# Skip weights, decay factors and bias parts off VectorE, a new order around the first mixing, and an earlier release of one bank at the end

### What is the reference?

```
z = x @ w_in + b_in              # split: ssm input (512) | gMLP u,v (2*512) | gate_a | gate_b
A (S5): h_t = a h_{t-1} + B u_t  (complex, 32 groups x 64 states), y = Re(C h) + D u, gelu, GLU
B (gMLP): u_b, v_b = split(gelu(z_b));  v_b = layer_norm(v_b)
          s = tril(W_s[head]) v + b[head]  in chunks of 128 positions;  y_b = u_b * s
m  = sigmoid(gate_a)*(y_a W_pa) + sigmoid(gate_b)*(y_b W_pb)
x1 = LN1(alpha*x + m W_o + b_o)
x2 = LN2(alpha*x1 + relu(x1 W_up + b_up)^2 W_down + b_down + sigmoid(x1 W_pg + b_pg)*(p W_ple))
```

### What does the change do?

- **Bias.** VectorE makes the three bf16 parts only (4 operations, not 10); two small transfers on SP put parts 1 and 2 into rows 1 and 2 of `vbias`. SP waits for VectorE's mark ahead of them, PE waits for them ahead of the first `v_in`.
- **Decay factors.** The first column of RHO is zeroed once; ScalarE copies the rest per scan (`rho_out`, 4 times), and a scan waits for it at its first recurrence. Each scan has one generator step fewer.
- **Skip weights.** `skip` is gone. ScalarE makes a diagonal f32 tile `dg[q % 2]` (identity times D) with `diag(q)`, PE adds it to the bank with one f32 matmul per block (lhsT = identity), and `t_out` copies all 512 columns. `diag(q+2)` stands behind `t_out(q)`.
- **Order.** ScalarE's `lt_out` now stands ahead of `v_norm`. `u_in(14)` and `u_in(15)` leave the loop, use banks 3 and 2, and stand behind `mix(0, 0)`, each behind the evacuation of the v tile in that bank; `within(0)`, `within(1)` follow, then `mix(0, 1)`. GpSimd's load of `Wgb[0]` waits for `u_in(15)` too. VectorE does 3 + 3 steps of `s5b` ahead of and between heads 0 and 1, `v_sample` behind head 1, then 14 steps.
- **End.** `down_out(3, 0, 0)` stands ahead of the sample rows.

```diff
+U_BANK = [0, 1] * 7 + [3, 2]
...
+            sp.wait_ge(dve_done, at("dve", "vbias"))
+            for i in (1, 2):
+                sp.dma_start(out=vbias[i:i + 1, :], in_=vb3[i][i:i + 1, :]).then_inc(ld_vb, 16)
...
+            g.wait_ge(pe_done, at("pe", "u", 15))
             load(Wgb[0], "w_in", 2560, ld_wgb[0])
...
-                for i in range(3):
-                    cp(vb3[i], bc_v)
-                    if i < 2:
-                        tt(bc_v, bc_v, vb3[i], ALU.subtract)
-                yield
-                for i in range(3):
-                    tt(vb3[i], vb3[i], ident[0:3, i:i + 1].to_broadcast([3, 512]), ALU.mult)
-                tt(vb3[0], vb3[0], vb3[1], ALU.add)
-                tt(vbias, vb3[0], vb3[2], ALU.add)
+                cp(vbias, bc_v)
+                tt(bc_v, bc_v, vbias, ALU.subtract)
+                yield
+                cp(vb3[1], bc_v)
+                tt(vb3[2], bc_v, vb3[1], ALU.subtract)
                 dve.mark("vbias")
...
-                cp(RHO, qs(rho, qt).unsqueeze(2).to_broadcast([128, 4, 128]))
-                memset(RHO[:, :, 0:1], 0.0)
-                yield
...
+                v.wait_ge(act_done, at("act", "RHO", qt))
...
-            v_sample()
-            skip(0)
-            skip(1)
+            tick(s5b, 3)
             mix(0, 0)
             mix(0, 1)
-            skip(2)
-            skip(3)
+            tick(s5b, 3)
             mix(1, 0)
             mix(1, 1)
+            v_sample()
             join()
-            tick(s5b, 15 + 6)
+            tick(s5b, 14 + 6 - 6)
...
-            down_out(3, 0, 4)
-            ln2_stats(3, 4, 0)
-            down_out(3, 1, 4)
-            ln2_moments(3, 4)
             for c in range(4):
                 down_out(3, 0, c)
+                if c == 0:
+                    down_out(3, 0, 4)
+                    ln2_stats(3, 4, 0)
+                    down_out(3, 1, 4)
+                    ln2_moments(3, 4)
...
+            def diag(q):
+                func(dg[q % 2], ident, AF.Copy, scale=c_["dsk"][:, q:q + 1])
+                act.mark("dg", q)
+            def rho_out(qt):
+                if qt:
+                    s.wait_ge(dve_done, at("dve", "scan", qt - 1))
+                copy(RHO[:, :, 1:128], rho[:, 4 * qt:4 * qt + 4].unsqueeze(2).to_broadcast([128, 4, 127]))
+                act.mark("RHO", qt)
             def t_out(q):
                 s.wait_ge(pe_done, at("pe", "T", q))
-                copy(T[:, q % 4, 128:512], PS[BANK_T[q]][:, 128:512])
+                copy(T[:, q % 4, :], PS[BANK_T[q]])
                 act.mark("T", q)
+                if q < 14:
+                    diag(q + 2)
...
+                for q in TURN_AT.get(n, []):
+                    lt_out(q)
                 if n >= 7:
                     v_norm(n - 7)
-                for q in TURN_AT.get(n, []):
-                    lt_out(q)
...
             v_norm(15)
+            u_out(14)
+            u_out(15)
+            v_norm(16)
             t_out(0)
             t_out(1)
-            v_norm(16)
...
+                t.wait_ge(act_done, at("act", "dg", q))
+                i = mm(bank[:, 0:128], ident, dg[q % 2], False, True)
                 done(i, "T", q)
...
+            mix(0, 0)
+            t.wait_ge(act_done, at("act", "v", 15))
+            u_in(14)
+            t.wait_ge(act_done, at("act", "v", 16))
+            u_in(15)
             within(0)
             within(1)
-            mix(0, 0)
+            t.wait_ge(act_done, at("act", "u", 15))
             mix(0, 1)
```

More of the change, by code:

```diff
@@ L277, in build @@
     vhs = sb("vhs", here[0] - 2048, [16, 512], BF16)
+    dg = [sb(f"dg{i}", here[0] - 1024 + 512 * i, [128, 128]) for i in range(2)]
     h0 = nxt("h0", [128, 2, 16, 16])
@@ L334, in build @@
         ld_cst, ld_b1, ld_c1, ld_ws, ld_bs, ld_id, ld_idb, ld_v, ld_h0 = (sem("ld_" + x) for x in ("cst", "b1", "c1", "ws", "bs", "id", "idb", "v", "h0"))
+        ld_vb = sem("ld_vb")
         ld_bv, ld_bdn, ld_bpg, ld_wub2 = sem("ld_bv"), sem("ld_bdn"), sem("ld_bpg"), sem("ld_wub2")
@@ L733, in consts @@
                 memset(Hp[:, :, :, 0:1], 0.0)
+                memset(RHO[:, :, 0:1], 0.0)
                 yield
@@ L844, in scan @@
                     yield
+                dve.mark("scan", qt)
                 Wf = [qs(W[r], qt).rearrange("p q k -> p (q k)") for r in range(2)]
@@ L860, in scan @@
                 dve.mark("H", qt)
[L862 to L868, removed]
             def sums():
@@ L959, in _ @@
             mix(3, 0)
-            skip(4)
-            skip(5)
             mix(3, 1)
@@ L974, in _ @@
                         tick(s5b, 2)
-                    for q in G_WITHIN.get(i, []):
-                        skip(q)
                     tick(s5b, 4 if i else 2)
@@ L1385, in u_out @@
                 s.wait_ge(pe_done, at("pe", "u", q))
-                func(uS[:, q, 0:512], PS[q % 2], AF.Identity, bias=c_["b_u"][:, q:q + 1])
+                func(uS[:, q, 0:512], PS[U_BANK[q]], AF.Identity, bias=c_["b_u"][:, q:q + 1])
                 act.mark("u", q)
@@ L1405, in _ @@
             act.mark("Bb")
+            rho_out(0)
             for n in range(22):
-                if n < 16:
+                if n < 14:
                     u_out(n)
@@ L1426, in _ @@
                     widen_C(0, (n // 19,))
+                if n in (15, 16):
+                    diag(n - 15)
+                if n in (11, 20):
+                    rho_out(1 + n // 20)
             v_norm(15)
+            u_out(14)
+            u_out(15)
+            v_norm(16)
             t_out(0)
             t_out(1)
-            v_norm(16)
             t_out(2)
@@ L1445, in _ @@
             widen_C(1)
+            rho_out(3)
             t_out(4)
@@ L1582, in within @@
                     t.wait_ge(dve_done, at("dve", "sgs"))
+                    t.wait_ge(ld_id, 16)
                     t.wait_ge(act_done, at("act", "Bb"))
@@ L1599, in within @@
                     for r in range(2):
-                        i = mm(bank[32 * jj:32 * jj + 32, :], Bb[:, r, q, :], CAp[:, r, q4, 3 - jj:19 - jj, :].rearrange("p a b -> p (a b)"),
-                               r == 0, r == 1, (0, 32 * jj))
+                        mm(bank[32 * jj:32 * jj + 32, :], Bb[:, r, q, :], CAp[:, r, q4, 3 - jj:19 - jj, :].rearrange("p a b -> p (a b)"),
+                           r == 0, False, (0, 32 * jj))
+                t.wait_ge(act_done, at("act", "dg", q))
+                i = mm(bank[:, 0:128], ident, dg[q % 2], False, True)
                 done(i, "T", q)
@@ L1612, in y_in @@
                 t.wait_ge(act_done, at("act", "T", last))
-                t.wait_ge(dve_done, at("dve", "tskip", last))
                 if q < 8 and q4 >= 2:
@@ L1658, in _ @@
                         t.wait_ge(dve_done, at("dve", "vbias"))
+                        t.wait_ge(ld_vb, 32)
                         t.wait_ge(pool_done, at("pool", "ones"))
@@ L1669, in _ @@
                 if n == 17:
-                    t.wait_ge(act_done, at("act", "u", 14))
+                    t.wait_ge(act_done, at("act", "u", 12))
                     for qt in range(4):
```

4 lines of the change are left out of this document (1 added, 3 removed).

### Where does the old version spend its time?

One profiled execution on the slowest core, in us unless ns is written; L12 is line 12 of the kernel. 1 busy time (PEld: TensorE's weight loads), 2 busy tenths in 40 slices (PEclk: granted clock), 3 DMA queues, 4 the chain that ended last, 5 costly groups with the idle time before them and its releaser, 6 DMA issues.

```text
span 1036.7 us, 17998 instructions; the slowest of 8 cores (1024.4 to 1036.7 us)
## 1 busy us (share of the span) xinstructions
PE 949.3 (92%) x5778; PEld 487.3 (47%) x5778; DVE 683.7 (66%) x1119; ACT 310.2 (30%) x461; POOL 116.8 (11%) x191
## 2 busy tenths in 40 slices
PE   2699869789999999899999999999999999999986
PEld 0354435355445445644444444444444445765434
DVE  6888968892455656645773585754667864854575
ACT  4455656344432212333100233001331001542100
POOL 2006630000200020000100020200201100100002
PEclk9899989898999999999999999999999999999988
DMA  9919997103799996188353378133583333586202
GB/s 132 169 29 110 115 109 117 21 22 67 120 132 151 194 113 91 35 251 227 119 163 110 104 220 264 57 112 119 140 284 120 103 101 97 173 244 195 66 3 82
DMA packets 98849, 131.75 MB, mean 127 GB/s; under 512 B 7107, under 2 KB 88899, under 8 KB 98182
## 3 DMA queue, kind: packets, MB, share of 16 engines
q1 hardware_dynamic: 81126, 93.81, 29.5%
q0 software_dynamic: 17632, 36.78, 28.2%
HBM read 156.48 MB, written 27.64 MB: 178 GB/s over the span
## 4 chain that ended last, share of the span: by engine, by line
PE 76%; DVE 9%; DMA 7%; issue 4%; ACT 2%; SPq 1%; POOL 1%; DVEq 0%; POOLq 0%; ACTq 0%
PE psa L1525 50%; PE psb L1525 24%; DMA xJ<-xT 2%; DMA Wu<-w_in 2%; DVE k L604 2%; DMA ring<-sc_w_up 2%; DVE strm L613 1%; SPq L376 1%; PE psa L1857 1%; ACT CAp L1299 1%; DVE merged L613 1%; DMA yT<-yS 1%; DVE psa L613 1%; DVE vb L604 1%; DVE yT L613 1%
## 5 line engine op out<-in xcount | busy, mean ns | idle before, releaser
L1525 PE MATMUL psa<-x1T,ring 128*128 128x512 bf16 (+1 forms) x1280 | 228.0, 338 | 5.2 <-DMA ring<-sc_w_up 3.8
L1525 PE MATMUL psb<-ring,hid 128*128 128x512 bf16 x896 | 201.8, 379 | 0.0
L1525 PEld LDWEIGHTS psa<-x1T,ring 128*128 128x128 bf16 x1280 | 121.5, 98 | 111.2 <-issue 11.2
L604 DVE TENSOR_TENSOR hid<-rl 128x512 bf16<-128x512 f32 (+1 forms) x160 | 94.0, 587 | 85.7 <-ACT rl L1302 83.4
L1302 ACT ACTIVATE rl<-psa,cst 128x512 f32<-128x512 f32 (+1 forms) x160 | 96.8, 605 | 140.3 <-PE psa L1525 115.7
L1525 PEld LDWEIGHTS psb<-ring,hid 128*128 128x128 bf16 x896 | 86.5, 98 | 104.1 <-issue 2.8
L1302 ACT ACTIVATE sig<-psa,bhalf 128x512 f32<-128x512 f32 (+1 forms) x100 | 60.2, 605 | 139.9 <-PE psa L1525 127.6
L1302 ACT ACTIVATE pgt<-pgt 128x512 f32<-128x512 f32 (+1 forms) x34 | 21.4, 629 | 269.1 <-DVE pgt L604 269.1
L1525 PE MATMUL psa<-xJ,Wgb 128*128 128x512 bf16 (+1 forms) x320 | 65.2, 348 | 3.2 <-DVE vb L604 3.2
L1525 PE MATMUL psa<-xJ,Wga 128*128 128x512 bf16 (+1 forms) x320 | 63.8, 343 | 2.0 <-DVE yT L613 2.0
L613 DVE SCALAR_TENSOR_TENSOR mgt<-sig,psa 128x512 f32<-128x512 f32 (+1 forms) x60 | 35.1, 585 | 45.8 <-PE psa L1525 35.9
(11 more groups left out here) (205 smaller groups left out, 1178.7 us busy)
## 6 DMA issues: line engine op xcount, KB each, us to landing
ring<-sc_w_up SPq DMA_DIRECT2D x128, 256.0 KB, 5.2
ring<-sc_w_down SPq DMA_DIRECT2D x112, 256.0 KB, 3.8
sc_w_up<-w_up POOLq DMA_DIRECT2D x8, 1024.0 KB, 24.8
sc_w_down<-w_down POOLq DMA_DIRECT2D x16, 512.0 KB, 17.7
strm<-x_tok SPq DMA_DIRECT2D x16, 512.0 KB, 7.3
o_y<-strm SPq DMA_DIRECT2D x15, 512.0 KB, 6.1
wlast<-sc_w_down SPq DMA_DIRECT2D x16, 256.0 KB, 6.1
xJ<-xT POOLq DMA_DIRECT2D x3, 1024.0 KB, 21.9
```

The lines of the kernel that those rows point to most:

```text
L604: did(v.tensor_tensor(out=out, in0=a, in1=b, op=op).then_inc(dve_done, 1))
L1525: return t.matmul(out, lhsT=lhsT, rhs=rhs, start=start, stop=stop, **kw)
```

### What were the times without the change?

| | us |
|---|---|
| median of 3 runs | 1108.11 |
| lowest, highest run | 1035.8, 1186.53 |
| profiled execution, whole | 1038.21 |
| its span on the slowest core (core 5) | 1036.7 |
| spans of all cores | 1024.4 to 1036.7 |
| busy on core 5: PE, VectorE, ScalarE, GpSimd | 949.3, 683.7, 310.2, 116.8 |

### Faster or slower?

The edit saved 0.68% of the run time.

| | before | with the change |
|---|---|---|
| median of 6 executions, us | 1037.28 | 1029.98 |
| ratio | 1 | 0.9932, 95% interval 0.991 to 0.9954 |
| profiled execution | 1038.21 | 1032.34 |
| its slowest core | 5: 1036.7 | 7: 1030.8 |
| mean of its eight spans | 1029.3 | 1023.5 |

The change takes 7.0 us off (5 to 9), within the 2% that count as no change here.

The account below looks back on a forecast made before the run. PE's chain of waits, mostly for VectorE, was taken to bound the kernel. Terms -1.4, -1.3, -1.7, -3.7 and -4.4 sum to -12.5 from 1038.21: 1026 us, own range 1020 to 1031, wider range 1016 to 1036.

Parts of the forecast that it names:

- rival 1: First mixing: the moved u_in run slow and mix(0, 1) starts 4 us later, giving 1030; chance 0.17.
- Projection and first mixing: Up to the first mixing: earlier mix(0, 1), -1.4 us; then fewer skips and waits on VectorE, -1.3 us.
- second mixing: Second mixing: VectorE's 1.86 idle and two skips go, first gate at 190.0 instead of 194.42; -1.7 us belong here.
- The f32 matmul: Skip-weight matmul on PE: assumed price 0.4 us each, the unknown, with 0.2 to 0.8 at 12 exposed places.
- Gates: 194 to 269 us: mgB wait 3.7, yT wait 1.39 and slow clock go, against f32 matmuls and stalls; -3.7 us.
- I take 1.9 twice: Gates: slow running behind each of two removed idle times, 1.9 us apiece, counted as 3.8 us saved.
- batch stall of 1.2: Gates: with two dg tiles, ScalarE's blocks 3 and 4 wait for copy and diagonal; 0.6 us per batch, 1.2 lost.
- 300 to 990: Unedited stretch behind the gates: VectorE and transfers shift with PE, so zero, 1 us either way.
- The end: Last quarter: PE goes on without its 4.0 wait, VectorE then late by about 1.2; last half 4.4 us earlier.
- Only the end pays: Rival: ScalarE's longer order eats the front's gain, leaving the end's 4.4 us, so 1034; chance 0.13.
- Relief whole: Rival: all VectorE loses ahead of the gates and the end at PE's pace arrive, 1017 to 1022; chance 0.15.
- the f32 matmul does not stream: Rival, in and just before the gates: 1.83 us each at 12 blocks costs 17.2, so 1042.9; chance 0.06.

Follow-up runs that it names:

- e7: Changed kernel with the first mixing back in its old order on PE, VectorE and ScalarE; 0.9927 of before.
- e8: Changed kernel with ScalarE's lt_out behind v_norm again, as before; 0.9914 of before.
- e6: Kernel before with only the skip weights moved from VectorE to a ScalarE diagonal and a PE f32 matmul; 0.9972 of before.
- e3: Changed kernel with the skip-weight diagonal and identity in bf16, so a bf16 matmul replaces the f32 one; 0.994 of before.
- e9: Kernel before with half of every ring transfer behind the first nine left out, outputs invalid; 0.9942 of before.
- e10: Changed kernel with half of every ring transfer behind the first nine left out, outputs invalid; 0.9881 of before.
- e1: Kernel before with only the end edited: VectorE takes tile 0's first half ahead of the sample rows; 0.9969 of before.
- e2: Changed kernel with the end put back as before, so only the front's edits remain; 0.9992 of before.

### Why was the prediction right where it was, and where it was not?

The time came out 4 us above the forecast, inside the range, and within 2% of before as I held likeliest; of the sum of -12.5 just over half arrived. In the mean of the eight cores of the profiles the parts are -4.5 up to `Wga`, -0.3 from there to `ring`, +2.6 in the middle and -3.6 at the end: -5.8, where the sum had -8.1, 0 and -4.4. That the measured time is the 1030 of rival 1 is chance; see below.

- **Projection and first mixing (-1.4, -1.3), second mixing (-1.7).** On core 7 both marks came where I put them (144.89 for 145.6, 189.93 for 190.0), but that is the luck of one core. On core 5, the one I had priced, `mix(0, 1)` started at 150.48 and the first gate at 195.6, later than before. In the mean `mix(0, 1)` moved from 146.65 to 146.12, 0.5 and not 1.4. In the mean `Wgb` moved 2.8 and 2.3 in two profiles, not 4.4, and the reasons were wrong: without the new order it moves as much (e7), without lt_out ahead more (e8), with the swap alone 1.8 (e6).
- **The f32 matmul, 0.4.** Measured 0.41. The step that failed is counting it in full at ten places in the gates: made 0.25 cheaper each, it bought 0.6 of 2.5 there and nothing at `Wga` (e3). As to the Trainium skill's four passes, "FP8 and Floating Point Precision" (TensorE Precision Notes): the trace writes two records for each, and 0.41 is 2.6 times the bf16 one of 0.16; the estimate of 0.22 worked out from that page was too low.
- **Gates, -3.7.** This is the term mis-sized, in its part "I take 1.9 twice" and the 1.39. The windows of before (length, PE busy, instructions, granted clock, DMA share and GB/s), core 5 and then core 7:

```profile
220.00:230.00 10.00, 6.34 (x49) 0.94 0.02 6
230.00:240.00 10.00, 9.97 (x64) 0.72 0.09 22
...
250.00:260.00 10.00, 8.58 (x67) 0.83 0.29 55
```

```profile
220.00:230.00 10.00, 6.36 (x58) 1.00 0.01 2
230.00:240.00 10.00, 9.50 (x89) 1.00 0.30 52
...
250.00:260.00 10.00, 10.00 (x58) 1.00 0.85 151
```

Both have the same wait for mgB (3.7 and 3.6). Behind it core 5 is at a mean of 0.72 and core 7 at 1.00, and the 1.4 for yS is on core 5 alone of the eight. So `Wgb` to `Wga` took 96.3 on core 5 (mean clock 0.91), 89.1 and 89.0 on cores 3 and 7 (0.98), 92.1 in the mean (0.94). With the change the shortest is 89.1 (0.99) and the mean 90.4 (0.97): the mgB wait of 3.7 and ten f32 matmuls of 0.41 cancel, and the gain of the stage, 1.7 in the mean, goes with clock that some cores had lost. The batch stall of 1.2 did not come (CAp 0.9 before and after).
- **300 to 990, "zero, 1 us either way".** Wrong in size and in sign: +2.6 and +0.8 in the mean of two profiles, +7.7 on core 7 against core 5. VectorE and transfers do not simply shift with PE: the term was put at nothing, and the waits for `ring` vary between 0.3 and 10.6 on a core. Over the 80 cores of those ten profiles these waits and the middle have a correlation of 0.95. Why the changed kernels have more of them in the mean stays open; with half the bytes they have not (e9, e10).
- **The end, -4.4.** PE without a gap and VectorE bounding, as said. PE and VectorE on core 7:

```profile
1013.26 7.15 PE L1536 MATMUL psa<-wlast,hid 128*128 128x256 bf16 x64
...
1021.76 0.42 DVE L611 TENSOR_TENSOR strm<-psa,strm 128x256 f32<-128x256 f32 x1
...
1022.82 0.42 DVE L611 TENSOR_TENSOR strm<-psa,strm 128x256 f32<-128x256 f32 x1
```

The last tile started 1.35 behind PE's end (1020.41), where I had 1.2. From the end of `ring` to the last half it is 30.28, against 34.57 on core 5 of before: 4.3. On six of the other seven the end was shorter before than on core 5, so it is 3.6 in the mean of the cores, and alone -3.3 (e1).
- **The rivals.** "Only the end pays" (0.13) is nearer to the truth than its chance: the front was worth 3.7 by difference (7.0 less 3.3) and 1.1 in e2. "Relief whole" and "the f32 matmul does not stream" are out. `u_in` took 5.05 for two at 138.09, late and slow as rival 1 had it, and on core 7 no later start of `mix(0, 1)` came of it. On seven cores it started at 144.3 to 146.2, on core 5 at 150.48, 3.5 later than before; but there `mix(0, 0)` already came some 4 later than elsewhere. So 1030 was reached by another way than rival 1's.
- **ScalarE's order.** By the Trainium skill, "ScalarE: Activation LUTs" (Rules for kernel authors), the swap should lose 3.4. It gained 2.3 alone (e6): the run disagrees here, as PE waited 3.7 for VectorE's mgB in the gates of before, and for ScalarE's CAp at most 1.0 and for its sig 0.4.

### What carries over to other kernels?

Price a term on all cores, not on the slowest: most of its waits are the same as theirs, its lost clock is not, and with the change another core is the slowest. A matmul that stands in a wait costs little, and making it cheaper gains little (0.6 of 2.5 here); the engine that is waited for decides. Where several cores load weights at full rate, look at how far apart they run, which goes with the waits here though no run set it, and at the groups with twice the bytes, and give VectorE other work between the halves of a norm whose factor comes from GpSimd.

### What I had not expected of the hardware

- Neighbours within 0.5 us of each other waited 5.8 us per core for their weights, those over 3 us apart 2.3; other pairings show less (-0.29 at most against -0.54).
- Behind the same idle time of 3.6 the granted clock may stay at 1.00 or fall to a mean of 0.72 over 10 us, on two cores of one execution.
- An f32 matmul of 128x128 in a bf16 stream: 0.41 us in two records; the bf16 one 0.16.
